# Stick-breaking decoder layer: all pieces of projection of a step placed between the triangle and the scores

## Chip, cores and metric

The kernel runs on all 8 cores of one Trainium2 chip. The metric is the device time in microseconds of the slowest core; timed runs of the kernel before have a median of 327.94 us.

## What is computed

One layer over 2048 tokens of width 1024. One projection gives eight groups of 512 columns: four for a short gated convolution, and q, k, v and a gate for stick-breaking attention with 8 heads of 64. Both results are gated, concatenated, mapped by one output projection, added to the residual and normalised. The part around the change is the attention:

```python
z = jnp.einsum('bhqd,bhkd->bhqk', qb, kb)            # qb is scaled by 1/sqrt(64)
strict = s_pos < t_pos
neg_log_keep = jnp.where(strict, jax.nn.softplus(z), 0.0)
after = lax.cumsum(neg_log_keep, axis=3, reverse=True) - neg_log_keep
log_w = jax.nn.log_sigmoid(z) - after
w = jnp.where(strict, jnp.exp(log_w), 0.0)
outs.append(jnp.einsum('bhqk,bhkd->bhqd', w, vb))
```

## The kernel before

Each core owns 256 of the 2048 tokens as queries (16 from each block of 128) and computes keys and values of all tokens itself. Every number of a matmul is kept as a high and a low half in 16 bits, so each product is made of three matmuls.

After a stage with the first projections (-11 to -1 in the code's slots) come 24 *steps*, n = 0 to 23, each of one block of 128 keys, from the last block to the first: steps 0 to 7 for all heads, 8 to 15 and 16 to 23 for one half of the heads each. On TensorE a step consists of

- `sums_within(n)` (lines 794 and 800): the *sums* of softplus over the block's keys, and the *triangle*, the cumulative sum inside the block. Both wait for `spl_done`, the low half of step n's softplus (line 1096).
- `scores(n + 2)` (lines 772 and 778): they go into the PSUM tensor that step n has used, and so wait until the weights of step n are read from it (`wt_done`).
- `values(n - 1)` (line 828, in two steps also 822): the weights times the values, into `o_acc`.
- *pieces* of projection (line 725). Each *unit* (a tile of k, v, of the gates and so on) is cut in 8 pieces. `FILL` deals out 41 units to the steps; a step has 8 to 19 pieces. `early_count(n)` says how many stand between the triangle and the scores; the rest stands behind the values.

VectorE works in program order too. Its loop over the steps is, in this order: `add_carry(n + 1)` (lines 1112 and 1119), `take_unit` of the units that end among the early pieces (line 1070), `clamp(n + 2)` (line 1083, waits for the scores of n + 2), `softplus_low(n + 1)` (line 1096), the low halves of the splits of the slot (line 1060), `softplus_guard(n + 2)` (line 1090), `take_unit` of the units that end among the late pieces, and then convolution and mixing. ScalarE has `weights(n)` (line 968), `softplus_high(n + 1)` (line 959), `weights_high(n)` (line 977), early units (line 917), the high halves of the splits (line 904), `softplus_terms(n + 2)` (lines 948 and 951), late units. GpSimd makes the low half of the weights (line 1292). A unit of q, k or v is taken first by ScalarE (high half), then by VectorE (low half), and its PSUM bank is free after that; the banks of the units alternate between two.

SyncE issues all loads; each waits for the split that frees its place in a ring of four. `END` and `BEGIN` hold for each unit whether it ends or begins in the early or in the late part of a step, in half steps; asserts, and the lists of what is taken where, follow from them.

Of the kernel before, what the change touches and what calls it, by code (L numbers as in the profile page):

```python
# [123 lines left out]
def fill_steps():  # L124

    steps, u0 = [[] for _ in range(NS)], NPRE
    for units, first, last in FILL:
        pieces = [(u0 + i, k) for i in range(len(units)) for k in range(PIECES)]
        count = last - first + 1
        for s in range(count):  # L130
            steps[first + s] += pieces[len(pieces) * s // count:len(pieces) * (s + 1) // count]
        u0 += len(units)
    return steps


FILLS = fill_steps()


def early_count(n):
    return (len(FILLS[n]) + 1) // 2  # L140


END = {u: 2 * (u - NPRE) for u in range(NPRE)}
# [1 line left out]
for _n, _pieces in enumerate(FILLS):  # L145
    for _i, (_u, _k) in enumerate(_pieces):
        _half = 2 * _n + (_i >= early_count(_n))
        if _k == 0:
            BEGIN[_u] = _half
        if _k == PIECES - 1:  # L150
            END[_u] = _half


def ends_at(n, early):
    at = early_count(n)
    return [u for u, k in (FILLS[n][:at] if early else FILLS[n][at:]) if k == PIECES - 1]
# [224 lines left out]
def layer_program(nc, x_own_rows, x_own, x_blocks, w_blocks, conv_taps_in, future_in, w_out, ln_gain, ln_bias, out):  # L381
    with ExitStack() as ctx:
# [252 lines left out]
        def _(pe):  # L635
# [219 lines left out]
            for n in range(NS):  # L855
                early = early_count(n)
                sums_within(n)
                for u, piece in FILLS[n][:early]:
                    unit_piece(u, piece)
                if n + 2 < NS:  # L860
                    scores(n + 2)
                if n >= 1:
                    values(n - 1)
                for u, piece in FILLS[n][early:]:
                    unit_piece(u, piece)
# [522 lines left out]
```

## Time and profile before

| | |
|---|---|
| median of the timed runs | 327.94 us (327.92 to 327.95) |
| the profiled execution | 329.15 us, span of its slowest core 327.4 us |
| spans of the 8 cores | 324.6 to 327.4 us |
| TensorE busy | 316.4 us |
| VectorE busy | 211.9 us |
| ScalarE busy | 189.6 us |
| GpSimd busy | 52.1 us |

A profile page shows one execution on the slowest core. In rows of the timeline the first number is the start in us from the begin of the span, the second the duration; xcount is how many instructions are merged; "128x640" is partitions by elements; in brackets stands how long the engine was idle before, and what released it. PE is TensorE, DVE VectorE, ACT ScalarE, POOL GpSimd. Matmuls are pipelined: one may start while the one before still drains.

### The profile page before, as it was taken

To read this page: it belongs to the slowest core of one execution; us is meant where nothing else is said; L and a number is where in the kernel's file an instruction comes from. 1 tells how busy PE (TensorE), PEld (TensorE's weight loads), DVE (VectorE), ACT (ScalarE), POOL (GpSimd) and SP (SyncE) were. 2 spreads that over 40 slices of the span, in tenths; PEclk is the share of its full clock that TensorE was granted. 3 is DMA by queue.
4 is the path that set the end of the run, shared out by engine and by line. 5 is a ranking of instruction groups with operands and counts; after the bars stand their busy time and mean duration, and the time that the engine had idled before them with its cause. 6 is when DMAs were issued, how large, how long until landed. Compare 5 with 4: busy or idle time off the path is not lost.

```text
span 327.4 us, 6568 instructions; the slowest of 8 cores (324.6 to 327.4 us)
## 1 busy us (share of the span) xinstructions
PE 316.4 (97%) x2782; PEld 202.1 (62%) x2782; DVE 211.9 (65%) x323; ACT 189.6 (58%) x267; POOL 52.1 (16%) x49
## 2 busy tenths in 40 slices
PE   7999999999999999999999899999999999999991
PEld 2564648645657565558874687557867576874440
DVE  2676595447645565465378557569879998778076
ACT  4666584375444745654666838954777657664221
POOL 2000000000101111202100110231422232343203
PEclk9999999999999999999999999999999999999998
DMA  5999980255501132041232352022033511000003
GB/s 142 264 265 285 325 281 3 71 190 192 192 5 14 52 130 64 2 130 36 95 130 87 109 192 66 2 64 66 2 128 128 195 66 64 3 3 0 2 0 128
DMA packets 13566, 34.16 MB, mean 104 GB/s; under 512 B 1760, under 2 KB 6368, under 8 KB 13536
## 3 DMA queue, kind: packets, MB, share of 16 engines
q1 hardware_dynamic: 13536, 33.73, 32.2%
q8 instruction: 22, 0.36, 0.4%
q14 instruction: 8, 0.07, 0.1%
HBM read 32.68 MB, written 1.05 MB: 103 GB/s over the span
## 4 chain that ended last, share of the span: by engine, by line
PE 75%; DVE 15%; ACT 4%; issue 3%; DMA 1%; DVEq 0%; SPq 0%; ACTq 0%
PE proj L725 48%; PE arg L735 7%; DVE w_lo L1060 4%; PE arg L800 4%; PE arg L778 3%; PE proj L745 3%; PE o_acc L828 3%; DVE sp L1119 2%; PE arg L875 2%; PE sums L745 2%; PE o_acc L745 2%; PE sums L794 1%; DVE sp_lo L1096 1%; DMA raw<-in_w_blocks_dram 1%; ACT wt_hi L977 1%
## 5 line engine op out<-in xcount | busy, mean ns | idle before, releaser
L1292 POOL TENSOR_TENSOR wt_lo<-wt,wt_hi 128x640 f16<-128x640 f32 (+11 forms) x24 | 41.4, 1725 | 237.2 <-ACT wt_hi L977 237.2
L725 PE MATMUL proj<-xo_hi,w_hi 128*128 128x256 f16 (+1 forms) x192 | 53.3, 277 | 0.0
L725 PE MATMUL proj<-xo_lo,w_hi 128*128 128x256 f16 (+1 forms) x192 | 53.2, 277 | 0.0
L725 PE MATMUL proj<-xo_hi,w_lo 128*128 128x256 f16 (+1 forms) x192 | 53.2, 277 | 0.0
L725 PE MATMUL proj<-w_hi,xt_hi 128*128 128x256 f16 (+1 forms) x160 | 47.1, 294 | 0.0
L725 PE MATMUL proj<-w_hi,xt_lo 128*128 128x256 f16 (+1 forms) x160 | 47.0, 294 | 0.0
L725 PE MATMUL proj<-w_lo,xt_hi 128*128 128x256 f16 (+1 forms) x160 | 47.0, 294 | 0.0
L1083 DVE TENSOR_SCALAR sp<-arg 128x640 f32<-128x640 f32 (+11 forms) x24 | 21.9, 912 | 32.5 <-PE arg L778 32.3
L1060 DVE SCALAR_TENSOR_TENSOR w_lo<-raw,w_hi 128x1024 f16<-128x1024 f32 (+2 forms) x31 | 36.8, 1214 | 3.0 <-ACT w_hi L904 2.7
L725 PE MATMUL proj<-xt_hi,w_hi 128*128 128x512 f16 x96 | 36.5, 380 | 0.1
L725 PE MATMUL proj<-xt_lo,w_hi 128*128 128x512 f16 x96 | 36.4, 379 | 0.0
L725 PE MATMUL proj<-xt_hi,w_lo 128*128 128x512 f16 x96 | 36.4, 379 | 0.0
L959 ACT ACTIVATE sp_hi<-sp 128x640 f16<-128x640 f32 (+11 forms) x24 | 19.3, 806 | 27.2 <-DVE sp L1119 25.1
L968 ACT ACTIVATE wt<-arg,p_bias 128x640 f32<-128x640 f32 (+11 forms) x24 | 20.7, 863 | 22.3 <-PE arg L800 19.9
L1119 DVE SCALAR_TENSOR_TENSOR sp<-sums,sp 1x160 f32<-1x160 f32 (+10 forms) x84 | 27.5, 327 | 5.7 <-PE sums L794 4.7
L904 ACT ACTIVATE w_hi<-raw 128x1024 f16<-128x1024 f32 (+2 forms) x31 | 28.1, 937 | 2.0 <-DMA raw<-in_w_blocks_dram 1.9
L948 ACT ACTIVATE sp<-sp 128x640 f32<-128x640 f32 (+11 forms) x24 | 19.2, 801 | 13.8 <-DVE sp L1083 13.7
L1090 DVE SCALAR_TENSOR_TENSOR sp<-arg,sp 128x640 f32<-128x640 f32 (+11 forms) x24 | 21.8, 909 | 5.9 <-ACT sp L951 5.7
L1096 DVE TENSOR_TENSOR sp_lo<-sp,sp_hi 128x640 f16<-128x640 f32 (+11 forms) x24 | 22.8, 949 | 1.2 <-ACT sp_hi L959 1.2
L725 PEld LDWEIGHTS proj<-xo_hi,w_hi 128*128 128x128 f16 x192 | 18.8, 98 | 4.5 <-issue 0.5
L1070 DVE SCALAR_TENSOR_TENSOR v_all<-proj,v_all 128x512 f16<-128x512 f32 x12 | 8.3, 688 | 19.7 <-ACT v_all L917 19.7
L725 PEld LDWEIGHTS proj<-xo_lo,w_hi 128*128 128x128 f16 x192 | 18.8, 98 | 3.5
(149 smaller groups left out, 585.6 us busy)
## 6 DMA issues: line engine op xcount, KB each, us to landing
raw<-in_w_blocks_dram SPq DMA_DIRECT2D x20, 512.0 KB, 4.5
raw<-in_x_blocks_dram SPq DMA_DIRECT2D x8, 512.0 KB, 4.9
raw<-in_w_out_dram SPq DMA_DIRECT2D x8, 512.0 KB, 4.1
k_all<-in_w_blocks_dram SPq DMA_DIRECT2D x8, 192.0 KB, 7.6
raw<-in_x_own_dram SPq DMA_DIRECT2D x4, 288.0 KB, 8.2
k_all<-in_w_blocks_dram SPq DMA_DIRECT2D x2, 512.0 KB, 9.6
v_all<-in_w_blocks_dram SPq DMA_DIRECT2D x2, 512.0 KB, 10.9
k_all<-in_x_blocks_dram SPq DMA_DIRECT2D x2, 512.0 KB, 14.4
```

What stands on the lines that cost most here:

```text
L725: last = mm(unit_banks[bank(u)][:, cols], lhs, rhs, start=start, stop=stop, skip_group_check=True)
L735: last = mm(unit_banks[bank(u)][:, cols], lhs, rhs, start=start, stop=stop, skip_group_check=True)
L745: last = mm(unit_banks[bank(u)][:, cols], lhs, rhs, start=start, stop=stop, skip_group_check=True)
L904: nc.scalar.activation(split_place(i)[0], raw_view(i), ACT.Copy, scale=split_scale(i))\
L959: nc.scalar.activation(seen(sp_hi[:, n % 2, :], n), seen(sp[:, n % 2, :], n), ACT.Copy)\
L968: nc.scalar.activation(seen(wt[:, :], n), seen(arg[n % 2][:, :], n), ACT.Exp, bias=p_bias[:, :], scale=1.0 / ROOT).then_inc(wt_done, 1)
L1060: stt(out=lo, in0=raw_view(i), scalar=split_scale(i), in1=hi, op0=ALU.mult, op1=ALU.subtract)\
L1083: nc.vector.tensor_scalar(seen(sp[:, n % 2, :], n), seen(arg[n % 2][:, :], n), 1.0 / ROOT, EXP_CLAMP, ALU.mult, ALU.min).then_inc(min_done, 1)
L1090: stt(out=e, in0=seen(arg[n % 2][:, :], n), scalar=1.0 / ROOT, in1=e, op0=ALU.mult, op1=ALU.max)\
L1096: nc.vector.tensor_tensor(seen(sp_lo[:, n % 2, :], n), seen(sp[:, n % 2, :], n), seen(sp_hi[:, n % 2, :], n), ALU.subtract).then_inc(spl_d ...
L1119: last = stt(out=at, in0=sums_of(n - 1, slice(row, row + 1), half), scalar=CARRY_MAX, in1=at, op0=ALU.min, op1=ALU.add)
L1292: nc.gpsimd.tensor_tensor(seen(wt_lo[:, n % 2, :], n), seen(wt[:, :], n), seen(wt_hi[:, n % 2, :], n), ALU.subtract).then_inc(wtl_done, 1)
```

## The change

All pieces of a step become early ones: TensorE's order in a step is sums and triangle, all pieces, scores, values, and then the sums of the next step. Since the lists of units that end early or late follow from the same function, ScalarE and VectorE take all units of a step in the place of the early ones.

```diff
 def early_count(n):
-    return (len(FILLS[n]) + 1) // 2
+    return len(FILLS[n])
```

## Rows read from the trace of the kernel before

**Rows 1.** Busy time by stretch, all steps: stretch, length, engines, granted clock, DMA, GB/s
```profile
72.00:302.00 230.00, 228.27 (x2204) 152.70 (x2203) 157.43 (x232) 143.11 (x185) 44.35 (x30) 1.00 0.24 79
```

**Rows 2.** Timeline of step 7: start us, us, engine, line, what
```profile
145.51 0.67 ACT L959 ACTIVATE sp_hi<-sp 128x576 f16<-128x576 f32 x1
...
149.54 0.20 PE L772 MATMUL arg<-future,root_id 128*128 128x32 f16 x2
...
150.19 0.39 PE L828 MATMUL o_acc<-wt_hi,v_all 128*64 128x112 f16 x8
...
150.30 0.82 DVE L1083 TENSOR_SCALAR sp<-arg 128x640 f32<-128x640 f32 x1 [5.05 <-PE arg L778]
...
150.91 0.28 PE L725 MATMUL proj<-xo_hi,w_hi 128*128 128x256 f16 x1
...
151.04 0.75 DVE L1096 TENSOR_TENSOR sp_lo<-sp,sp_hi 128x576 f16<-128x576 f32 x1
```

**Rows 3.** Groups by line, VectorE, 71.2 to 292.4 us: busy us, mean ns | idle before
```profile
L1096 DVE TENSOR_TENSOR sp_lo<-sp,sp_hi 128x640 f16<-128x640 f32 (+10 forms) x22 | 21.3, 967 | 0.0
L1083 DVE TENSOR_SCALAR sp<-arg 128x640 f32<-128x640 f32 (+9 forms) x22 | 21.2, 962 | 31.9 <-PE arg L778 31.8
```

**Rows 4.** Busy time by stretch, instructions of the tile o_acc alone
```profile
80.60:292.00 211.40, 14.70 (x352) 10.56 (x352) 1.36 (x2) 0.59 (x1) 1.00 0.24 79
```

**Rows 5.** Timeline, scores to clamp in steps 5 and 6
```profile
123.52 0.22 PE L772 MATMUL arg<-future,root_id 128*128 128x64 f16 x2
...
124.56 1.22 DVE L1083 TENSOR_SCALAR sp<-arg 128x1024 f32<-128x1024 f32 x1 [4.45 <-PE arg L778]
...
136.54 0.20 PE L772 MATMUL arg<-future,root_id 128*128 128x32 f16 x2
...
137.38 0.69 DVE L1070 SCALAR_TENSOR_TENSOR v_all<-proj,v_all 128x512 f16<-128x512 f32 x1 [4.18 <-ACT v_all L917]
...
137.98 0.75 DVE L1083 TENSOR_SCALAR sp<-arg 128x576 f32<-128x576 f32 x1
```

**Rows 6.** Timeline, VectorE, the longest low half
```profile
209.69 1.92 DVE L1096 TENSOR_TENSOR sp_lo<-sp,sp_hi 128x896 f16<-128x896 f32 x1
```

**Rows 7.** Timeline, the sums of step 19 and the low half before them
```profile
276.43 1.02 DVE L1096 TENSOR_TENSOR sp_lo<-sp,sp_hi 128x832 f16<-128x832 f32 x1
...
276.90 0.29 PE L725 MATMUL proj<-xo_hi,w_lo 128*128 128x288 f16 x1
277.50 0.28 PE L794 MATMUL sums<-sp_hi,ones 128*32 128x208 f16 x4 [0.32 <-DVE sp_lo L1096]
```

**Rows 8.** Timeline, TensorE, from the pieces of step 7 to the sums of step 8
```profile
155.94 0.27 PE L725 MATMUL proj<-xo_lo,w_hi 128*128 128x256 f16 x1
156.05 0.27 PE L725 MATMUL proj<-xo_hi,w_lo 128*128 128x256 f16 x1
156.25 0.26 PE L794 MATMUL sums<-sp_hi,ones 128*32 128x144 f16 x4
```

**Rows 9.** Timeline, TensorE, the scores in step 10
```profile
183.35 0.27 PE L725 MATMUL proj<-xo_hi,w_lo 128*128 128x256 f16 x1
184.47 0.20 PE L772 MATMUL arg<-future,root_id 128*128 128x32 f16 x2 [0.85 <-DVE k_all L1070]
```

**Rows 10.** Timeline, the low half of step 23 and what waits for it
```profile
299.56 1.23 DVE L1096 TENSOR_TENSOR sp_lo<-sp,sp_hi 128x1024 f16<-128x1024 f32 x1 [1.18 <-ACT sp_hi L959]
...
300.84 0.61 PE L800 MATMUL arg<-sp_hi,tri 128*128 128x512 f16 x2 [0.42 <-DVE sp_lo L1096]
```

**Rows 11.** VectorE's timeline, and TensorE's pieces alone (line 725), step 16
```profile
251.59 4.41 DVE L1060 SCALAR_TENSOR_TENSOR w_lo<-raw,w_hi 128x1024 f16<-128x1024 f32 x3
...
257.32 1.30 DVE L1119 SCALAR_TENSOR_TENSOR sp<-sums,sp 1x160 f32<-1x160 f32 x4
...
253.60:256.80 3.20, 3.04 (x18) 1.63 (x18) 1.00 0.60 152
258.30:262.40 4.10, 4.05 (x18) 1.68 (x18) 1.00 0.38 150
```

## Prediction

> **What bounds the kernel now.** I read the table by stretch first, for the steps alone: from 72 to 302 us TensorE is busy 228.27 of 230 us and VectorE 157.43, at a granted clock of 1.00, the upper level of 2.4 GHz [rows 1]. Durations of pipelined matmuls overlap, so I checked that this is real work: two matmuls of 256 columns start 0.11 us apart right through a stretch of pieces [rows 8]. So TensorE sets the time of the steps. No engine can be made faster to gain anything there, and whatever makes TensorE wait is paid in full.
>
> The next question is what keeps TensorE from waiting. I read the timeline around one step, step 7, for that [rows 2]. The scores of step 9 start at 149.54, the values of step 6 at 150.19, the late pieces at 150.91. VectorE clamps the scores at 150.30 and only then, at 151.04, forms the low half of step 8's softplus, for which the sums of step 8 wait. Its high half was there since 145.51 + 0.67 = 146.18. The low half sat behind the clamp in VectorE's queue, and the clamp had to wait for the scores. Nobody lost time by that: the low half ended at 151.79, in the middle of the late pieces, and TensorE asked for it only at 156.25 [rows 2, 8]. The late pieces are the cover of this chain.
>
> **What the change removes, adds and moves.** No instruction is added or taken away, and the projection work is the same. In steps 0 to 23 the late half of the pieces moves ahead of the scores. By the order of the loops three things follow. (a) Values are followed at once by the next sums, so the chain scores, clamp, low half is covered by the values alone. (b) All units that end in a step are taken before the clamp, by ScalarE and VectorE. (c) ScalarE's splits and exponentials of a step stand behind these takes. The DMA queue issues the same loads in the same order; each waits for a split four places earlier, splits are at most three in a step, and a step takes some 7 to 13 us, so I put (c) and the loads at nothing. GpSimd's low half of the weights is used one step later, as before: nothing.
>
> *Term 1, the uncovered chain.* It occurs at the end of steps 0 to 21. From the start of the values the clamp starts after 150.30 - 150.19 = 0.11 us; clamp and low half overlap by 0.08 (150.30 + 0.82 against 151.04) [rows 2]; a TensorE instruction that did wait for a low half started 0.05 after its end (276.43 + 1.02 = 277.45, then 277.50) [rows 7]. In step 7 this makes 0.11 + 0.82 - 0.08 + 0.75 + 0.05 = 1.65 us, of which the values cover 0.72: TensorE would stand for 0.93. Over the 22 steps: the clamps take 21.2 us and the low halves 21.3 [rows 3]; minus 22 x 0.08 = 1.8; plus 22 x 0.16 = 3.5; together 44.2. The cover is the values, busy 14.70 in the 21 steps that have them [rows 4], less what each run's last matmul still drains after the next work has started (0.08 each, an estimate: matmuls last 0.27 at a cadence of 0.11 and overlap by more than half [rows 8]; 21 x 0.08 = 1.7): 13.0. That leaves 31.2. One low half took 1.92 where the widest form of all, in step 23, took 1.23 [rows 6, 10]; I count it at about 1.1, which takes off 0.8: **30.4**.
>
> *Term 2, units that end right before the scores.* At present only step 6 has the case on the record: the scores start at 136.54, ScalarE takes the unit first, VectorE at 137.38, and the clamp can start only at 137.98, 1.44 us after the scores' start [rows 5]. Without such a unit it starts 0.76 (step 7) to 1.04 us (step 5) after it, mean 0.90 [rows 2, 5]. After the change the last piece of a q, k or v unit stands right before the scores in steps 1, 4, 5, 6, 15, 17, 20 and 21 (8 of them; the groups of FILL end there). Steps 7, 10 and 13 end with a unit that needs no such pair of copies. Step 6's clamp and low half are in term 1, its delay is not, so all eight count: 8 x (1.44 - 0.90) = **4.3**.
>
> *Term 3, what comes back.* TensorE now starts the sums 0.20 us after the last piece where the cadence is 0.11 [rows 8]; that 0.09 is lost 22 times and would lie inside the wait: -2.0. In step 10 it waits for a key unit that has only just ended: the scores start at 184.47, 1.12 after the last piece at 183.35, so 1.0 us goes [rows 9]; after the change eight pieces of gate projection stand between: -1.0. The wait of the sums of step 19 (277.50 against 276.90, less cadence and 0.09) is part of the new one: -0.4 [rows 7]. Sum **-3.4**.
>
> *Term 4, two small places.* At the end of step 22 there is no clamp in front, but the softplus of step 23 is late already (0.42 us of wait) [rows 10], and one take and one mix now stand ahead of it with less work behind. The bounds are 0 and a whole low half, 1.23; I take 0.45. In step 5 the first piece needs a weight split in the slot before: one split takes 4.41 / 3 = 1.47 us at most and starts with the low half's end [rows 11]; sums and triangle stand in between and hide most of it: 0.2 of 0 to 1.5. Sum **+0.6**.
>
> Together 30.4 + 4.3 - 3.4 + 0.6 = **31.9 us**. The profiled execution took 329.15 us (span 327.4 and 1.75 around it) and would come to 361.1. The median of the timed runs is 1.2 below it, 327.94, so the sum gives 359.8; I predict **360.0**.
>
> **What else could be late.** VectorE has the most to do between one low half and the next clamp in step 16: three splits (251.59, 4.41), then guard, output and carry, which ends at 257.32 + 1.30 = 258.62 [rows 11]. That is 7.1 us behind the low half. The step's pieces take 3.04 + 4.05 = 7.09 us, and sums, triangle and scores some 1.5 more, so it is just hidden [rows 11]. The take of step 17's first unit, 0.46, fits too.
>
> **Rivals.**
> A. *Not slower: the low half doesn't wait behind the clamp.* If VectorE or the scheduling let it run as soon as its high half is there, no wait would open and term 3 alone would count: 327.9 - 3.4 = 324.5. The point of decision is whether the low half of step n+1 starts before the scores of n+2 end. Against it: 4.9 us lay between high half and low half in step 7, with VectorE idle [rows 2]. Two chances in 100.
> B. *The second chain is uncovered too.* Splits, guard and carry don't fit behind the pieces in the steps with two or three splits and in the short steps 18 to 21. If each of the nine steps 7 to 10, 14, 16 and 19 to 21 lost another 1 to 1.5 us, that would add 9 to 13: about 371. The margin of step 16 is about 1.4 us, which speaks against it, but it is thin [rows 11]. 12 in 100.
> C. *The chain is shorter.* Takes overlap with the scores (term 2 to 0) and idle TensorE makes the reads of PSUM no slower: 355; with every clamp already there when the values start, another 0.11 x 22 = 2.4 less: 353. 14 in 100.
> D. *The clock falls.* TensorE would stand 0.9 to 2.3 us in each step. No row shows matmuls below 2.4 GHz; after a wait of 1.0 us the clock stayed at 1.00 [rows 1, 9]. If after the five longest waits a half step's pieces (4.05 us [rows 11]) ran at 1.2 GHz, each would cost 4.05 more: 360 + 20 = 380. 4 in 100. The Trainium skill, "TensorE: Matmul & The Clock Gate", Part 1, says that activity releases a throttle which otherwise holds the array at half its clock; by that rule every wait opened here is a risk, and the trace so far bears only the harmless side out.
>
> **How the numbers follow.** My sum as it stands, with its own range of 355 to 366, has 68 in 100, C 14, B 12, D 4, A 2. Leaving out A, D, and the outer part of B gives **350 to 368**. A difference of 2%, 6.6 us, is about what can be told from none. Every case but A is slower by more: faster 0.01, same 0.02, slower 0.97.
>
> **What would show it.** In the profile after, TensorE's sums wait for the low half of VectorE in nearly every step, some 33 us in total, at most 2.3 us at once; TensorE's busy time is unchanged within a few us and its share about 88%. In the timeline of step 7 the next sums start 1.6 to 1.7 us after the values' start. In steps 4, 5, 6, 20 and 21 the wait is 2.0 to 2.3. The step 10 wait for keys is gone, the clock stays at 1.00. I would be wrong if low halves ran ahead of clamps (A), if matmul cadence went to 0.22 us for 256 columns (D), or if the clamps started more than 1.5 us after the scores' start for want of VectorE (B).

## Result and the profile after

The change makes the kernel slower by 12.7%: the ratio of the times is 1.127, with a 95% interval of 1.123 to 1.130. The median of undisturbed runs is 370 us (368.5 to 371.8), against 360 forecast. The profiled execution took 369.88 us, the span of its slowest core is 368.1, which is 40.7 more than the 327.4 of before; 31.9 were forecast.

Some runs had the cores of one or both dies at a clearly lower clock, before and after alike, so experiments are compared below by the median span of the undisturbed cores over all runs: 326.0 us for the kernel before, 365.9 for the changed one.

The busy time of the changed kernel:

```profile
PE 323.7 (88%) x2782; PEld 206.6 (56%) x2782; DVE 207.7 (56%) x323; ACT 189.4 (51%) x267; POOL 48.4 (13%) x49
```

TensorE's share is the 88% that was forecast. But its busy time rose by 7.3 us (from 316.4) with the same 2782 matmuls, which was not: instructions took longer. The waits of TensorE from 72 to 340 us, by what ended them (us in total, times, longest):

```profile
PE sums L794 <- DVE sp_lo L1096: 31.8, 21, 2.2
PE proj L725 <- DVE k_all L1070: 2.2, 1, 2.2
PE arg L800 <- DVE sp_lo L1096: 1.3, 1, 1.3
```

The first and the third line are the waits for low halves, 22 of them, 33.1 us in total. The second, at a projection matmul, is new and was not forecast. The wait of the scores for a key unit [rows 9] is gone. Now the timeline of step 7, which answers to [rows 2]:

```profile
169.00 0.20 PE L772 MATMUL arg<-future,root_id 128*128 128x32 f16 x2
...
169.65 0.39 PE L828 MATMUL o_acc<-wt_hi,v_all 128*64 128x112 f16 x8
...
169.77 0.82 DVE L1083 TENSOR_SCALAR sp<-arg 128x640 f32<-128x640 f32 x1 [10.38 <-PE arg L778]
...
170.51 0.75 DVE L1096 TENSOR_TENSOR sp_lo<-sp,sp_hi 128x576 f16<-128x576 f32 x1
...
171.31 0.26 PE L794 MATMUL sums<-sp_hi,ones 128*32 128x144 f16 x4 [0.88 <-DVE sp_lo L1096]
```

From the start of the values (169.65) to the sums (171.31) it takes 1.66 us; 1.65 were worked out. Clamp and low half have their old durations. VectorE idles 10.38 us for the scores, then TensorE idles for VectorE: each waits for the other in turn.

The sums of steps 5, 6, 7, 21 and 22 show the longest waits, as forecast (2.0 to 2.3 us):

```profile
122.52 0.36 PE L794 MATMUL sums<-sp_hi,ones 128*32 128x192 f16 x4 [2.02 <-DVE sp_lo L1096]
...
139.13 0.29 PE L794 MATMUL sums<-sp_hi,ones 128*32 128x224 f16 x4 [2.15 <-DVE sp_lo L1096]
...
155.63 0.30 PE L794 MATMUL sums<-sp_hi,ones 128*32 128x256 f16 x4 [2.05 <-DVE sp_lo L1096]
...
322.44 0.29 PE L794 MATMUL sums<-sp_hi,ones 128*32 128x224 f16 x4 [2.10 <-DVE sp_lo L1096]
...
334.20 0.40 PE L794 MATMUL sums<-sp_hi,ones 128*32 128x240 f16 x4 [2.15 <-DVE sp_lo L1096]
```

Behind them lies the surprise. TensorE's timeline after the first of them:

```profile
122.97 0.82 PE L800 MATMUL arg<-sp_hi,tri 128*128 128x384 f16 x2
123.59 0.85 PE L800 MATMUL arg<-sp_lo,tri 128*128 128x384 f16 x2
124.23 0.42 PE L725 MATMUL proj<-xo_hi,w_hi 128*128 128x256 f16 x1
124.44 0.42 PE L725 MATMUL proj<-xo_lo,w_hi 128*128 128x256 f16 x1
...
125.88 0.27 PE L725 MATMUL proj<-xo_hi,w_lo 128*128 128x256 f16 x1
125.99 0.27 PE L725 MATMUL proj<-xo_hi,w_hi 128*128 128x256 f16 x1
```

Matmuls of 256 columns start 0.21 us apart up to 125.7 and 0.11 apart from 125.88 on. That is 1.2 GHz and then 2.4. The table by stretch has six such stretches on this core (length; TensorE, its weight loads, VectorE, ScalarE, GpSimd; granted clock; DMA share and GB/s):

```profile
122.25:126.00 3.75, 3.48 (x22) 2.05 (x23) 3.71 (x5) 2.20 (x3) 0.00 (x0) 0.54 0.18 61
139.50:143.00 3.50, 3.50 (x13) 1.31 (x11) 3.35 (x6) 1.77 (x2) 0.00 (x0) 0.52 0.32 84
156.50:160.00 3.50, 3.50 (x17) 2.22 (x16) 2.84 (x5) 1.63 (x2) 0.00 (x0) 0.51 0.45 136
310.00:313.75 3.75, 3.75 (x23) 2.12 (x16) 2.56 (x5) 1.94 (x3) 0.00 (x0) 0.54 0.03 7
323.75:327.25 3.50, 3.50 (x19) 2.51 (x17) 3.39 (x8) 0.98 (x1) 1.08 (x2) 0.51 0.00 0
334.00:337.50 3.50, 3.30 (x15) 1.18 (x16) 2.34 (x5) 2.48 (x4) 0.00 (x0) 0.51 0.00 0
```

Each stretch gives away 3.5 x (1 - 0.51) = 1.7 us of clock, nearly all of it under work; such a stretch is called a *drop* below. Five stand behind the five waits above, the fourth behind a wait of 1.62 us. The other cores have three or four drops each; on all seven one stands behind the second line of the table of waits (2.16 us, step 13), where this core has none. Every core of every version, the kernel before included, has one more behind the last step, where TensorE runs out of work; that one isn't counted.

The page's row of the granted clock says the same in 40 slices:

```profile
PEclk9999999999999898989999999999999998988998
```

The balance is taken from the starts of TensorE's work: from the sums of step 0 to the triangle of step 23, on the slowest core. Before (the triangle stands at 300.84 [rows 10]):

```profile
67.04 0.21 PE L794 MATMUL sums<-sp_hi,ones 128*32 128x32 f16 x4
```

After:

```profile
65.59 0.21 PE L794 MATMUL sums<-sp_hi,ones 128*32 128x32 f16 x4
...
341.55 0.60 PE L800 MATMUL arg<-sp_hi,tri 128*128 128x512 f16 x2
```

That is 233.80 us before and 275.96 after, 42.2 more. A core without drops needs 267.55 (see "Holding the clock"), so 33.8 are not the clock. The waits make them up: 33.1 for the low halves, 2.2 for the bank and 0.8 for the triangle of step 23, less the three waits of before (0.8 + 0.4 + 0.3 = 1.5) and some 0.8 for the gaps at the restart of the sums. The other 8.4 are the six drops, which lengthen the steps that they stand in by 1.35, 1.68, 1.67, 1.68, 1.37 and 0.69 us; the last is small because on this core the triangle of step 23 comes so late that it no longer waits its 0.8 us. This core began its steps 1.45 us earlier than the slowest one of before, which leaves the 40.7 measured.

### The profile page after: what moved, and what is told of

Read it like the earlier page. It is cut to its first block, busy times and chain, and to the rows that moved or that the text cites. A ratio compares the mean times of both kernels' runs of the same rounds, so it can differ in the third digit from the quotient of the medians.

```text
span 368.1 us, 6568 instructions; the slowest of 8 cores (364.2 to 368.1 us)
## 1 busy us (share of the span) xinstructions
PE 323.7 (88%) x2782; PEld 206.6 (56%) x2782; DVE 207.7 (56%) x323; ACT 189.4 (51%) x267; POOL 48.4 (13%) x49
## 4 chain that ended last, share of the span: by engine, by line
PE 75%; DVE 17%; issue 2%; ACT 2%; DMA 2%; SPq 1%; DVEq 0%; ACTq 0%
PE proj L725 53%; DVE sp L1083 6%; PE arg L800 5%; DVE sp_lo L1096 5%; PE arg L735 4%; PE proj L745 3%; PE arg L778 2%; PE sums L794 2%; DMA k_all<-in_w_blocks_dram 2%; PE arg L875 2%; PE sums L745 1%; PE o_acc L745 1%; DVE k_all L1070 1%; ACT k_all L917 1%; SPq L612 1%
## 5 line engine op out<-in xcount | busy, mean ns | idle before, releaser
L1292 POOL TENSOR_TENSOR wt_lo<-wt,wt_hi 128x640 f16<-128x640 f32 (+11 forms) x24 | 37.6, 1568 | 268.2 <-ACT wt_hi L977 268.2
L725 PE MATMUL proj<-xo_hi,w_hi 128*128 128x256 f16 (+1 forms) x192 | 54.8, 286 | 2.2 <-DVE k_all L1070 2.2
L725 PE MATMUL proj<-xo_lo,w_hi 128*128 128x256 f16 (+1 forms) x192 | 54.7, 285 | 0.0
L725 PE MATMUL proj<-xo_hi,w_lo 128*128 128x256 f16 (+1 forms) x192 | 54.5, 284 | 0.0
L725 PE MATMUL proj<-w_hi,xt_hi 128*128 128x256 f16 (+1 forms) x160 | 48.3, 302 | 0.0
L725 PE MATMUL proj<-w_lo,xt_hi 128*128 128x256 f16 (+1 forms) x160 | 48.2, 301 | 0.0
L725 PE MATMUL proj<-w_hi,xt_lo 128*128 128x256 f16 (+1 forms) x160 | 48.1, 301 | 0.0
L794 PE MATMUL sums<-sp_hi,ones 128*32 128x160 f16 (+11 forms) x88 | 6.1, 258 | 31.8 <-DVE sp_lo L1096 31.8
L1060 DVE SCALAR_TENSOR_TENSOR w_lo<-raw,w_hi 128x1024 f16<-128x1024 f32 (+2 forms) x31 | 32.7, 1081 | 1.2 <-ACT w_hi L904 1.1
L1070 DVE SCALAR_TENSOR_TENSOR k_all<-proj,k_all 128x512 f16<-128x512 f32 x14 | 9.7, 691 | 37.8 <-ACT k_all L917 37.8
```

The source lines that it names most:

```text
L725: last = mm(unit_banks[bank(u)][:, cols], lhs, rhs, start=start, stop=stop, skip_group_check=True)
L1060: stt(out=lo, in0=raw_view(i), scalar=split_scale(i), in1=hi, op0=ALU.mult, op1=ALU.subtract)\
L1070: stt(out=lo, in0=like(src, lo), scalar=PROJ_SCALE, in1=hi, op0=ALU.mult, op1=ALU.subtract)\
L1292: nc.gpsimd.tensor_tensor(seen(wt_lo[:, n % 2, :], n), seen(wt[:, :], n), seen(wt_hi[:, n % 2, :], n), ALU.subtract).then_inc(wtl_done, 1)
```

## The experiments

**The low half ahead of the clamp.** Is it the queue of VectorE?

```diff
                     add_carry(n + 1)
+                    softplus_low(n + 1)
                 for u in ends_at(n, True):
                     take_unit(u)
                 if n + 2 < NS:
                     clamp(n + 2)
-                if n + 1 < NS:
-                    softplus_low(n + 1)
```

> The changed kernel with one edit on VectorE: the low half of step n+1 is put ahead of the takes and of the clamp of n+2; TensorE's order stays as changed. Theory (the sums wait only because the low half stands behind the clamp in the queue): the 33.1 us of waits of the sums go, and with them the stretches at 1.2 GHz behind the longest of them (six times 1.7 us on the slowest core). 370 - 33 - 10 = 327, within 2% of the kernel before; the 2.2 us wait for a PSUM bank in step 13 may stay. Rival (values followed by sums are slow in themselves, or the chain guard, carry, high half becomes the wait): more than half of the 41 us stays, 350 or more.

Measured: 344.6 us, so 21.3 of the 39.9 come back; neither side was right. Up to 259 us the sums wait for no low half any more, so what they had waited for is what stood ahead of it in VectorE's queue, the takes and the clamp. But new waits stand at other places (start, duration, idle and releaser, TensorE on core 0):

```profile
118.55 0.28 PE L725 MATMUL proj<-xo_hi,w_hi 128*128 128x256 f16 x1 [1.25 <-DVE w_lo L1060]
...
211.65 0.38 PE L725 MATMUL proj<-xt_hi,w_hi 128*128 128x512 f16 x1 [2.21 <-DVE u_conv L1077]
...
226.36 0.28 PE L725 MATMUL proj<-xo_hi,w_hi 128*128 128x288 f16 x1 [3.87 <-DVE k_all L1070]
...
278.53 0.28 PE L794 MATMUL sums<-sp_hi,ones 128*32 128x192 f16 x4 [1.47 <-DVE sp_lo L1096]
...
287.00 0.28 PE L794 MATMUL sums<-sp_hi,ones 128*32 128x208 f16 x4 [2.02 <-DVE sp_lo L1096]
...
316.73 1.03 PE L800 MATMUL arg<-sp_hi,tri 128*128 128x512 f16 x2 [2.44 <-DVE sp_lo L1096]
```

All of TensorE's waits there add up to 16.5 us, and every core still has two to four drops. VectorE now stands in front of the low half until ScalarE's high half comes, and what is queued behind it, the takes that free PSUM banks, comes late. The wait at 211.65 shows it; VectorE on the same core:

```profile
209.93 1.09 DVE L1096 TENSOR_TENSOR sp_lo<-sp,sp_hi 128x896 f16<-128x896 f32 x1 [3.78 <-ACT sp_hi L959]
211.05 0.46 DVE L1077 SCALAR_TENSOR_TENSOR u_conv<-proj,u_conv 128x288 f32<-128x288 f32 x1
```

The 3.87 us in step 13, where it was 2.16, are another matter: there VectorE's take waits for ScalarE's, which stands behind the high half and the carry. TensorE now comes to that place earlier, because the sums of the step no longer wait 1.64 us.

**The same edit in the kernel before.**

> The kernel before with the same edit on VectorE. Theory: the late pieces hide the chain, so only its two small waits for low halves (0.32 and 0.42 us) can go: no change, 327 to 329. Rival (the order on VectorE matters by itself): faster or slower by over 3 us.

Measured: 332.2 us, 6 more than before. The rival was right. The clamp heads the longer chain (exponential, logarithm, guard, carry), and now it stands behind a low half for which VectorE waits (core 6):

```profile
292.56 1.16 DVE L1096 TENSOR_TENSOR sp_lo<-sp,sp_hi 128x960 f16<-128x960 f32 x1 [1.13 <-ACT sp_hi L959]
293.75 1.22 DVE L1083 TENSOR_SCALAR sp<-arg 128x1024 f32<-128x1024 f32 x1
```

In the last steps TensorE waits for low halves again, 3.14 us at once in step 23. From the sums of step 0 to the triangle of step 23 it takes 4.65 us more; on three of the four undisturbed cores of the profiled execution the clock falls around that long wait, and they lose another 2.7 us behind it.

**Units out of the way of both.** The low half goes between the takes and the clamp, and k, v and h units that end with the step are taken late.

```diff
                 for u in ends_at(n, True):
                     take_unit(u)
-                if n + 2 < NS:
-                    clamp(n + 2)
                 if n + 1 < NS:
                     softplus_low(n + 1)
+                if n + 2 < NS:
+                    clamp(n + 2)
...
+def taken_late(n, u):
+    return UNITS[u][0] in "kvh" and FILLS[n][-1] == (u, PIECES - 1)
...
```

> The changed kernel with VectorE's order: units that end within the step, low half of n+1, clamp of n+2; k, v and h units that end with the step's last piece are taken in the late place. Theory (e1 lost its 17 us because the takes stood behind a low half that waits for its high half): neither the takes nor the clamp hold up anything; waits under 6 us, mostly in the short steps 18 to 22, and the bank in step 13; undisturbed cores at 325 to 333. Rival (the chain through guard, carry and high half is too long for this order of TensorE anywhere): like e1, 344.

Measured: 343.8 us, as the rival said. TensorE's waits are 15.9 us, in step 13 for the bank and in step 14 and short steps for low halves. The wait for the bank is 3.87 us once more although the take now stands ahead of the low half, so the low half was not its cause. Neither of the two other orders of VectorE makes TensorE's new order free of waits.

**Holding the clock.** Matmuls without use fill most of each wait. `WAITS` holds the idle time measured behind each step's values, in us; step 14 is left out because the bank they write is still read there. The added wait keeps them from overwriting sums that the carry still reads.

```diff
+WAITS = [0.98, 1.48, 1.04, 1.30, 2.02, 2.15, 2.05, 0.88, 0.93, 1.03, 1.45, 1.54, 1.64, 1.73, 0, 1.51, 1.03, 1.61,
+         1.57, 1.62, 2.10, 2.15, 0, 0]
...
                     values(n - 1)
+                if WAITS[n] > 0:
+                    pe.wait_ge(carry_added, n + 1)
+                for i in range(round((WAITS[n] - 0.35) / 0.11)):
+                    mm(sums[:, 0:OWN], tri[:, :], xo_hi[:, i % DCH, :, HALO:RUN_H], start=True, stop=True,
+                       skip_group_check=True)
```

> The changed kernel with matmuls without use behind the values of steps 0 to 21 (all but 14), 4 to 16 of 256 columns each, so that TensorE stands still for some 0.3 us instead of 0.9 to 2.2; what they write is overwritten by the next sums, and the sums start as late as before. Theory (the waits cost their own time plus the drop of the clock behind the longest): the sums start no earlier, but the granted clock stays at 1.00, which gives back six drops of 1.7 us less what lay in a wait: 370 - 9 = 361. Rival (the 10 us beyond the waits come from something else, the bank in step 13 and slower instructions): 368 to 371.

Measured: 360.3 us. Of the six undisturbed cores of the profiled execution two have no drop, and four have one each, all between 239 and 245 us, behind the one long wait that this edit leaves, that for the bank in step 13. Before, the eight cores had three to six. The kernel does 222 matmuls more and is 5.6 us faster. What the drops cost on the typical core is therefore about 5.6 us, less than on the slowest, because most cores have three or four. It is a measured cost of the clock. With the two cores without a drop as the measure, every step of the changed kernel that has no drop is equally long to within 0.01 us, on all eight cores, and every step with one is longer, by 1.3 to 1.7 us (on core 3 the last by 0.69). From the sums of step 0 to the triangle of step 23 it takes 267.55 us without drops, 272.2 with three, and 275.96 with core 3's six.

**The bank in step 13.** Its chain in the changed kernel:

```profile
238.95 1.57 DVE L1119 SCALAR_TENSOR_TENSOR sp<-sums,sp 1x224 f32<-1x224 f32 x4
...
240.61 1.00 ACT L959 ACTIVATE sp_hi<-sp 128x960 f16<-128x960 f32 x1 [2.81 <-DVE sp L1119]
241.52 0.93 ACT L977 ACTIVATE wt_hi<-wt 128x896 f16<-128x896 f32 x1
242.36 0.58 ACT L917 ACTIVATE k_all<-proj 128x512 f16<-128x512 f32 x1
...
242.97 0.69 DVE L1070 SCALAR_TENSOR_TENSOR k_all<-proj,k_all 128x512 f16<-128x512 f32 x1 [2.45 <-ACT k_all L917]
...
243.81 0.28 PE L725 MATMUL proj<-xo_hi,w_hi 128*128 128x288 f16 x1 [2.16 <-DVE k_all L1070]
```

Step 13 ends unit k, then has a c unit and an h unit. The h unit needs the bank of the k unit, and between them stands only the c unit. ScalarE takes the k unit behind the high half, which waits for the carry. Scores and values used to stand in this gap. The edit moves that one take ahead:

```diff
                 weights(n)
+                sooner = ends_at(n, True)[:1] if n == 13 else []
+                for u in sooner:
+                    take_unit(u)
                 if n + 1 < NS:
                     softplus_high(n + 1)
```

> The changed kernel; in step 13 alone ScalarE takes the key unit that ends third in the step ahead of the high half of the softplus instead of behind it and the high half of the weights. Theory: the 2.16 us wait of a projection matmul for a PSUM bank in step 13 goes, and with it the drop of the clock that stands behind it on most cores (1.7 us): undisturbed cores go from 365.5 to 361.5 or 362. Rival (the bank comes free late for the work on VectorE ahead of it, not for ScalarE's order): the wait stays within 0.5 us and the time within 1.

Measured: the wait is gone; 364.5 us, 1.4 less than the changed kernel (ratio to before 1.122, 1.118 to 1.126), where 3.9 were expected. The wait itself gave what it should: between cores without a drop there, step 13 is 2.32 us shorter. But the drops appear elsewhere: in the profiled execution cores 1, 4 and 7 have two each (spans 360.4 to 361.8 us), core 0 four (362.6), core 5 five (363.9), and cores 2, 3 and 6 six each (366.1 to 366.9), some of them behind a wait of 1.48 us, with the same 31.8 us of waits of the sums on cores 0 and 1. So which wait is followed by a drop is not fixed by its length alone; what else decides it is open.

**Both at once.**

> The changed kernel with the useless matmuls behind the values and with ScalarE's earlier take in step 13, both at once. Theory (the time of the change is waits of the sums, the bank in step 13, and drops of the clock, and nothing else): with clock and bank out, undisturbed cores are above those of the kernel before by the waits of the sums alone less what came back, 325.3 + 33 - 1.5 = 357, clock 0.996 on all of them. Rival (some cost is still unnamed): 360 or more.

Measured: 357.4 us, as expected to 0.4; clock 0.993 to 0.998 on all cores of the profiled execution, and no drop on any of the eight; ratio to before 1.095 (1.093 to 1.097). This is the run that closes the account: without clock and bank, what remains of the change is 31.4 us, the waits for low halves less what came back (33.1 - 1.5 = 31.6).

**Where the takes of the last units stand.** As in the kernel before, they go behind the guard.

```diff
+def taken_late(n, u):
+    return UNITS[u][0] in "kv" and FILLS[n][-1] == (u, PIECES - 1)
...
 def ends_at(n, early):
-    at = early_count(n)
-    return [u for u, k in (FILLS[n][:at] if early else FILLS[n][at:]) if k == PIECES - 1]
+    return [u for u, k in FILLS[n] if k == PIECES - 1 and taken_late(n, u) != early]
```

> The changed kernel, but a k or v unit whose last piece is the last of the step is taken in the late place, behind the exponentials on ScalarE and the guard on VectorE, as before the change. Theory: in steps 1, 4, 5, 6, 15, 17, 20 and 21 the clamp starts 0.3 to 0.7 us earlier, waits fall from 33.1 to about 29 us and the longest to about 1.8; with them most of the drops of the clock go: 370 - 4 - 8 = 358. Rival (the clock drops by another cause than the long waits): 366.

Measured: 359.1 us, 6.8 less. The waits of the sums of steps 2, 5, 6 and 7 fell as expected, to 0.78, 1.55, 1.77 and 1.36 from 1.48, 2.02, 2.15 and 2.05. But the total is 30.7 and not 29, since three waits of short steps grew, the last one to 2.62; two to three drops remain. That a late take pushes the carry back in short steps is my reading; it wasn't tried apart.

**How many pieces must stay late.** One or two of a step's 8 to 19 pieces are left behind the values; with one:

```diff
 def early_count(n):
-    return len(FILLS[n])
+    return len(FILLS[n]) - 1
```

> The changed kernel with the last piece of each step left behind the values (0.37 to 0.87 us). Theory: the waits fall by 21 times 0.65 and by the takes' 4.3, from 33 to about 15 us, the longest to some 1.3, no drops but the one at step 13's bank: undisturbed cores at 365.5 - 18 - 5 = 342. Rival (cost by the number of pieces moved): 360.

> The changed kernel with the last two pieces of each step left behind the values (0.7 to 1.7 us of work there, and the units that end with a step are taken in the late place). Theory: waits of the sums fall from 33 us by 21 times 1.3 and by the takes' 4.3, to under 5; no drops of the clock; undisturbed cores at 365.5 - 33 + 4 - 6 = 330 or 331. Rival (it is the even split that matters, so that the cost goes with the number of pieces moved, 2 of some 13 fewer moved of 6): 355.

| pieces left late | waits for low halves, us | bank, us | median span, us |
|---|---|---|---|
| none (the change) | 33.1 | 2.2 | 365.9 |
| one | 17.1 | 2.2 | 348.2 |
| two | 10.4 | 2.2 | 339.5 |
| half (before) | 0.7 | 0 | 326.0 |

The cost goes with the cover, not with the count of pieces moved: the first late piece brings 17.7 us, the second 8.7, the other two to seven of a step together 13.5. The 17.7 are not cover alone: the takes of last units go back to their late place with it (6.8 us in the run above), and only one or two drops are left on a core.

My numbers for both runs were too low, by 6 and 9 us, because in short steps waits of up to 2.5 us stay. The one of 2.07 us, in both runs, comes through the carry: VectorE waits 2.13 us for ScalarE's copy of a value unit, which stands behind the high half and so behind the carry, and then take, clamp and low half follow. That part of rival B is true as soon as the takes stand late. The longest, 2.51 us with one late piece, is another: the low half follows the clamp at once but takes 2.69 us, where the same one took 1.15 in the changed kernel.

```profile
312.45 1.23 DVE L1083 TENSOR_SCALAR sp<-arg 128x1024 f32<-128x1024 f32 x1 [1.08 <-PE arg L778]
313.59 2.69 DVE L1096 TENSOR_TENSOR sp_lo<-sp,sp_hi 128x960 f16<-128x960 f32 x1
```

GpSimd's low half of the weights runs beside it (313.38 to 315.26); whether that is why was not tried.

**A small gain.** The one longer wait of the kernel before that the change did remove can be removed alone:

```diff
 def early_count(n):
-    return (len(FILLS[n]) + 1) // 2
+    return len(FILLS[n]) - 2 if n == 10 else (len(FILLS[n]) + 1) // 2
```

> The kernel before with one step changed: in step 10, twelve of the fourteen pieces stand before the scores and two behind the values. Theory: the 0.85 us wait of the scores for the second key unit goes, since six pieces of the gate unit now stand between, and two late pieces of 0.87 us each still cover the low half: 1.0 us faster than before, 327. Rival (late pieces are too few, the sums of step 11 wait as long): no change.

Measured: ratio 0.9966 (0.9951 to 0.9980), so 0.3% or 1.1 us by whole runs, but the median span falls only from 326.0 to 325.6, and from the sums of step 0 to the triangle of step 23 it takes 233.3 us instead of 233.8 on every core: half of what was expected. Step 10 is 0.91 us shorter, and step 12 becomes 0.43 longer, where the scores now wait for ScalarE's weights:

```profile
207.98 0.21 PE L772 MATMUL arg<-future,root_id 128*128 128x32 f16 x2 [0.26 <-ACT wt L968]
```

The rest of the 1.1 us lies outside these steps, where nothing was changed, and isn't shown to be a gain. It is still the fastest version of this study, by about 0.5 us.

## Why the prediction was wrong

The direction was right and the main mechanism is the one named; the time was 10 us too low and lay outside the range.

- *Term 1 and 2, the uncovered chain and the last units*: 30.4 + 4.3 = 34.7 us from start to start in steps 0 to 21, or 32.7 less term 3's restart gaps of 2.0; measured 31.8 + 1.3 = 33.1 of idle time, less gaps of some 0.8: 32.3. Right in sum and in step 7.
- *Term 3, what comes back*: the key unit's wait in step 10 went, worth 0.91 us there when taken alone, for the 1.0 forecast, and the two small ones merged. The restart gaps gave less than forecast: steps 0 to 3 grew by 0.95, 1.45, 1.00 and 1.26 us with waits of 0.98, 1.48, 1.04 and 1.30, so 0.03 or 0.04 a step came back where 0.09 was taken. That this 1.2 us doesn't show in the sum, because terms 1 and 2 were too large by about as much, is luck.
- *Term 4, step 22 and step 5*: the triangle of step 23 waits 0.8 us on every core (0.4 before) but the slowest, and there not at all, where matmuls ahead of it ran at 1.2 GHz; the first piece of step 5 does not wait. 0.4 measured, 0.6 forecast.
- *The clock.* This is the step that failed: the forecast held it at 1.00 and put its fall at nothing. Rival D had 4 in 100, on the ground that after a wait of 1.0 us the clock stayed up. That row said nothing of waits of 2 us, and my own working gave five of those. The rival was also priced too high: 4.05 us for each drop, where the steps grew by 1.7 at most, 8.4 us for six drops on the slowest core and 4.7 for three, so that 380 stood for it instead of the 370 that came. Holding TensorE busy in the waits gave 5.6 us back. The Trainium skill, "TensorE: Matmul & The Clock Gate", Part 1, says that activity releases a throttle which otherwise holds the array at half its clock. The trace now agrees, with 0.51 to 0.54 of the clock in the stretches behind waits of 1.6 to 2.2 us on the slowest core.
- *"All units that end in a step are taken before the clamp", cost nothing beyond term 2.* This step failed too, and missed 2.2 us. I asked whether VectorE had time before the clamp, and it had. I did not ask when each PSUM bank comes free inside a step. With scores and values out from between the pieces, unit and unit but one stand closer together, and in step 13 too close.
- *Rival A* fell by the order of starts in every step; *rival C* fell by the clamp's unchanged distance. *Rival B* did not happen in the changed kernel: its waits beside the sums' are only the bank's, which B did not name.

The run with clock and bank taken out lands at 1.095 of the kernel before, which is 1.095 x 327.94 = 359.1 us on the scale of the forecast of 360.0. So these two terms are the whole of the error, to about 1 us.

## What to carry to other kernels

Work that fills a queue engine's time is worth most right behind the instruction whose result another engine must turn round: a reordering that keeps all work but strips the cover from a turn-round costs that turn-round each time, here 22 times 1.5 us. Then ask three things of every new wait: how long it is, whether the clock falls behind it, and which buffers now come free too late because neighbours in the queue moved together. When rows show the clock only behind short waits, price its fall behind long ones as a likely case, not as a remote one.

## What the hardware showed

TensorE's granted clock fell to 1.2 GHz behind waits of 1.6 to 2.2 us in a stream of otherwise dense matmuls, in one run also behind a wait of 1.48, and each time the stretch at the lower level gave away 1.7 us of clock. It did not fall behind every such wait: the same program with the same waits had from two to six drops on the cores of one execution. Steps of the changed kernel with a drop grew by 1.3 to 1.7 us, and its steps without one were equal on all cores to 0.01 us. Adding 222 matmuls without use made the kernel faster by 5.6 us.
